# A hybrid attention and mixture-of-experts layer: a residual product moved, down products of two blocks ahead of half a chunk, and new orders at the beginning and the end

**Profile.** One profiled execution on the slowest core, in us unless ns is written; L12 is line 12 of the kernel. 1 busy time (PEld: TensorE's weight loads), 2 busy tenths in 40 slices (PEclk: granted clock), 3 DMA queues, 4 the chain that ended last, 5 costly groups with the idle time before them and its releaser, 6 DMA issues.

```text
span 1119.5 us, 12902 instructions
## 1 busy us (share of the span) xinstructions
PE 1057.5 (94%) x5146; PEld 451.8 (40%) x5146; DVE 279.4 (25%) x640; ACT 172.5 (15%) x285; POOL 8.5 (1%) x29
## 2 busy tenths in 40 slices
PE   9999999999999999999999889888999899988987
PEld 7866676544343434443333232323333232222332
DVE  3643455342222223331211111111111111111111
ACT  3532344300000000000100000000000000000001
POOL 1000000000000000000000000000000000000000
PEclk9999999999999999999999999999999899999999
DMA  9594127799999999999999999999999999999996
GB/s 335 101 367 161 76 97 297 292 412 417 417 423 429 427 429 427 429 430 431 432 432 430 430 430 431 431 430 429 433 431 431 423 431 432 433 431 424 429 429 277
DMA packets 37931, 427.48 MB, mean 382 GB/s; under 512 B 6243, under 2 KB 8388, under 8 KB 17924
## 3 DMA queue, kind: packets, MB, share of 16 engines
q1 hardware_dynamic: 35588, 426.34, 91.4%
q10 hardware_dynamic: 2304, 0.59, 0.2%
HBM read 424.29 MB, written 2.62 MB: 381 GB/s over the span
## 4 chain that ended last, share of the span: by engine, by line
PE 61%; DMA 31%; DVE 5%; issue 1%; ACT 1%; SPq 0%; DVEq 0%; POOL 0%; POOLq 0%
PE bank L1894 21%; DMA store<-in_w_down_dram 18%; PE bank L1944 15%; DMA store<-in_w_gate_up_dram 13%; PE bank L1473 5%; PE bank L1482 4%; PE bank L1672 4%; PE bank L1812 3%; PE bank L1546 2%; PE bank L1874 2%; DVE flow L1327 2%; PE bank L1913 1%; DVE flow L1320 1%; DVE flow L1325 1%; ACT flow L832 1%
## 5 line engine op out<-in xcount | busy, mean ns | idle before, releaser
L1894 PE MATMUL bank<-store,flow 128*64 128x512 f32 x2048 | 452.3, 598 | 11.1 <-DMA store<-in_w_gate_up_dram 10.2
L1894 PEld LDWEIGHTS bank<-store,flow 128*64 128x64 f32 x2048 | 144.7, 138 | 313.3 <-issue 292.9
L1944 PE MATMUL bank<-store,flow 128*64 128x512 f32 x992 | 232.2, 620 | 34.2 <-DMA store<-in_w_down_dram 21.9
L1320 DVE TENSOR_SCALAR flow<-bank 128x512 f32<-128x512 f32 x32 | 22.1, 692 | 605.5 <-PE bank L1894 605.5
L1944 PEld LDWEIGHTS bank<-store,flow 128*64 128x64 f32 x992 | 75.0, 142 | 170.9 <-issue 144.0
L832 ACT ACTIVATE flow<-flow 128x512 f32<-128x512 f32 x32 | 20.2, 630 | 446.9 <-DVE flow L1320 446.9
L1821 PE MATMUL bank<-qkT 64*128 64x512 f32 x248 | 61.8, 615 | 0.0
L1473 PE MATMUL bank<-store 128*128 128x512 f32 x128 | 57.2, 595 | 0.0
L848 ACT COPY qkT<-bank 128x512 f32<-128x512 f32 x31 | 18.1, 585 | 212.8 <-PE bank L1944 212.8
L1482 PE MATMUL bank<-store 128*128 128x256 f32 x192 | 42.7, 380 | 0.8 <-issue 0.8
L1482 PEld LDWEIGHTS bank<-store 128*128 128x128 f32 x192 | 36.2, 190 | 7.1 <-issue 2.4
(11 more groups left out here) (322 smaller groups left out, 634.7 us busy)
## 6 DMA issues: line engine op xcount, KB each, us to landing
store<-in_w_gate_up_dram SPq DMA_DIRECT2D x38, 4096.0 KB, 26.8
store<-in_w_down_dram SPq DMA_DIRECT2D x60, 2048.0 KB, 18.5
store<-in_w_gate_up_dram SPq DMA_DIRECT2D x51, 2048.0 KB, 14.7
store<-in_w_in_dram SPq DMA_DIRECT2D x6, 2048.0 KB, 21.3
store<-in_w_out_dram SPq DMA_DIRECT2D x1, 4096.0 KB, 18.0
store<-in_w_down_dram SPq DMA_DIRECT2D x3, 1024.0 KB, 30.7
store<-in_w_in_dram SPq DMA_DIRECT2D x2, 1024.0 KB, 9.3
store<-in_w_gate_up_dram SPq DMA_DIRECT2D x2, 1024.0 KB, 7.4
```

The source lines that it names most:

```text
L1894: ins = mm(dst[SLOTS * hf:SLOTS * (hf + 1), :], rows[:, c:c + SLOTS], store[:, slot_at(j, odd) + c0:slot_at(j, odd) + c0 + 512], start=Fal ...
L1944: ins = mm(dst[SLOTS * hf:SLOTS * (hf + 1), :], turned[:, c:c + SLOTS], w[:, hf * 512:(hf + 1) * 512], start=f == 0, stop=f == KT - 1)
```

**Old kernel.**

- median of 3 runs: 1122.05 us (1121.31 to 1122.17)
- the profiled execution's own time, its span: 1121.43 us, 1119.5 us
- PE (TensorE matmul) busy: 1057.5 us, 94% of the span
- DVE (VectorE), ACT (ScalarE) busy: 279.4 us, 172.5 us
- HBM read: 424.29 MB, 381 GB/s over the span
- chain that ended last, by engine: PE 61%, DMA 31%, DVE 5%
- first projection piece: two transfers of 1024 KB, median from issue to landing: 9.3 us

**Computes.**

```python
h = x + jnp.concatenate([oa, ob], axis=-1) @ w_out[l]
return h + _moe(_rmsnorm(h, norm2_w), w_router, b_router, w_gate_up, b_gate_up, w_down, b_down)

# _moe: 32 experts, top 4 of each token; each expert's weights are 1024x2048 and 1024x1024
def expert_block(args):
    xblk, e = args
    gu = xblk @ w_gu[e] + b_gu[e]
    gate = jnp.minimum(gu[:, :D_FF], SWIGLU_LIMIT)
    up = jnp.clip(gu[:, D_FF:], -SWIGLU_LIMIT, SWIGLU_LIMIT)
    act = (up + 1.0) * gate * jax.nn.sigmoid(SWIGLU_ALPHA * gate)
    return act @ w_dn[e] + b_dn[e]
```

**Modification.** At the beginning three of nine idle products at the head are dropped, the small `wba` transfer goes from ScalarE's queue to SyncE's, and the first projection unit starts when three of four turned pieces of the input are there, waiting for the fourth at k = 4. The residual product (0, 1) leaves the router's end for block 0. In blocks 0 and 1 the halves of the chunk are made in the order 1, 0, and a down product comes ahead of the second half. In `last_two` two `combine` products go ahead of the last half down product, and the other two follow it directly.

```diff
@@ sync
             sp.dma_start(piece(0)[:, 4:], win[:, 4:, c0:c0 + 512]).then_inc(ld_win[0], 16)
+            sp.wait_ge(consts, 1)
+            sp.dma_start(wba[:, :, 0:2 * HG], win[:, :, C_BA:C_BA + 2 * HG]).then_inc(ld_ba, 16)
@@ scalar
             act.wait_ge(consts, 1)
-            act.dma_start(wba[:, :, 0:2 * HG], win[:, :, C_BA:C_BA + 2 * HG]).then_inc(ld_ba, 16)
@@ vector, sorted_rows
-                for half in range(2):
-                    dve.wait_ge(ch_psum, 16 if chunk == 7 else 2 * chunk + half + 1)
+                for i, half in enumerate((1, 0) if isinstance(chunk, int) and chunk < 2 else (0, 1)):
+                    dve.wait_ge(ch_psum, 16 if chunk == 7 else 2 * chunk + i + 1)
@@ tensor
-            for _ in range(9):
+            for _ in range(6):
                 mm(bank[7][:, 0:S], ones[:], ones[:].unsqueeze(1).to_broadcast([P, 2, P]), start=True, stop=True)
...
                             if u == 1 and (c, k) == (0, 4):
+                                pe.wait_ge(xnT_ready, 2 * T)
                                 pe.wait_ge(ld_win[0], 16)
...
-            pe.wait_ge(xnT_ready, 2 * T)
+            pe.wait_ge(xnT_ready, 2 * T - 1)
             unit(1)
...
             Tally(pe, cnt_psum).mark(ins)
-            add_residual(0, 1)
             gather(0, range(5, KT))
@@ chunk_half
-                if half == 0:
-                    pe.wait_ge(chosen_ready, T * c + T)
+                pe.wait_ge(chosen_ready, T * c + T)
                 if isinstance(c, int) and c == 7:
                     pe.wait_ge(held, half + 1)
                 elif not isinstance(c, int) or c:
-                    pe.wait_ge(xs_ready, 2 * c + (half - 1))
+                    pe.wait_ge(xs_ready, 2 * c)
+                else:
+                    pe.wait_ge(up_step, 2)
@@
             def first_rest():
+                add_residual(0, 1)
+                turn_gates(0)
+                chunk_half(0, 1)
+                turn_act(0)
                 add_residual(1, 0)
-                turn_gates(0)
-                chunk_half(0, 0)
-                turn_act(0)
-                add_residual(1, 1)
                 pe.wait_ge(actT_ready, 1)
                 pe.wait_ge(SGT_ready, 1)
                 down(0, 0)
-                chunk_half(0, 1)
                 down(0, 1)
-                pe.wait_ge(xs_ready, 2)
+                chunk_half(0, 0)
+                pe.wait_ge(xs_ready, 1)
+
+            def second_block():
+                gate_up(1, 1)
+                add_residual(1, 1)
+                pe.wait_ge(y_ready, 1)
+                combine()
+                turn_act(1)
+                chunk_half(1, 1)
+                turn_gates(1)
+                pe.wait_ge(actT_ready, 2)
+                pe.wait_ge(SGT_ready, 2)
+                down(1, 0)
+                chunk_half(1, 0)
+                down(1, 1)
+                pe.wait_ge(xs_ready, 3)
@@ last_two
                 down(b + 1, 0, last_at=slot_at(0, odd))
-                down(b + 1, 1, last_at=slot_at(0, odd))
 
                 pe.wait_ge(y_ready, b + 1)
                 combine(ts=(0,))
+                down(b + 1, 1, last_at=slot_at(0, odd))
+                combine(ts=(1,))
                 pe.wait_ge(SGT_ready, b + 2)
                 pe.wait_ge(y_ready, b + 2)
-                combine(final=True, ts=(0,))
-                combine(ts=(1,))
-                combine(final=True, ts=(1,))
+                combine(final=True)
 
             gate_up(0, 0, beside={3: offsets})
             first_rest()
-            expert_block(1, 1, 1)
+            second_block()
             expert_block(2, 0)
```

**Predicted.** The prediction took the full DMA stream of expert weights (220 to 1107 us), its start, holes and tail to set the end; gains of 1.2, 0.9, 0.5 and 0.4 us sum to 3.0 us, giving 1119.0 us, between 1117.2 and 1120.9.

**Effect.** New time over old: 0.9981, so close to no change.

The changed kernel takes 1120.46 us (median of 20 runs, 1119.47 to 1123.63) against 1122.22 us before (20 runs, 1120.98 to 1124.63). The ratio is 0.9981, 95% interval 0.9974 to 0.9987: 2.1 us faster, between 1.5 and 2.9. The profiled execution has a span of 1117.9 us where it was 1119.5.

The account below looks back on a forecast made before the run.

Parts of the forecast that it names:

- The beginning: At the first projection: a start about 2 us earlier, then a wait for the first weight piece's second half; counted 1.2 us.
- The residual product taken from ahead of the first load: Before the expert-weight stream: moving this product behind the first load's release starts the stream earlier; counted 0.9 us.
- The down products ahead of half a chunk: In the stretch at 418 GB/s: earlier load releases can close holes in the stream, though most stay; counted 0.5 us.
- The end: In the tail: one combine pair (0.9 us) leaves it, the other pushes the last down product by half; counted 0.4 us.
- That TensorE's work counts nothing once the stream runs: From 220 to 1107 us, DMA engines full: TensorE's savings count only where they start the stream earlier; no separate size.
- The rival: Front's lead lost to waits, only moved residual and tail remain, chunk order costs a microsecond: 1122.5 us; no separate chance.

**Why the prediction had the direction and a gain that is too large.**

The main cause of the measured gain is the new beginning: three idle products fewer, the small `wba` transfer on another queue, and a first projection that starts on three of four turned pieces. With it alone the kernel was 1.1 us faster (ratio 0.9990, 0.9981 to 0.9999), and in its trace every load of expert weights issued in blocks 0 and 1, from the first one behind the front on (216.95 for 218.30 us), goes out about 1.35 us earlier, and block 2 starts 1.36 us earlier (270.48 for 271.84 us). With all of the change but the beginning the time was that of before (0.9999, 0.9990 to 1.0008). What each of the three edits of the beginning gives was not separated.

The forecast was 3.0 us; measured were 2.1 us (1.5 to 2.9), or 0.19%, just inside the band of 0.2% that the prediction gave a chance of 0.28, and not beyond it, which it gave 0.68. That the time lies in the forecast range does not bear out the sum: three of its four terms, 1.8 us together, gave 0.1 us (between 1.1 faster and 0.9 slower) in the run that had them without the beginning.

- **The beginning, forecast 1.2 us: held.** The projection could start 2.0 us earlier (10.43 us) and then met the second half of the first weight piece at 12.77 us, as said; 1.38 us of the lead were left at its end.
- **The residual product taken from ahead of the first load, forecast 0.9 us: the step that failed.** The load did go out 0.86 us earlier for it. But the step held that the stream of weights, once begun, absorbs what TensorE does behind it, because the DMA engines read as full from 220 us on. In block 0 it does not: with four more such products (3.5 us) behind the start of the stream the kernel lost 3.0 us, with the same four ahead of it 3.4 us, each about 1.2 us to either side. In the first of these runs the first load went out at 216.01 us, as early as in the changed kernel, but the load behind the first four was issued at 238.36 instead of 235.23 us, 0.32 instead of 3.55 us ahead of the landing before it; it landed 7.75 instead of 4.89 us after that landing, and from 236 to 240 us the DMA engines moved 180 instead of 430 GB/s. The change took one product from ahead of these loads and had one more made in block 1, within the same stretch: from the first load to the start of block 2 it was 53.54 us before and 54.67 us after, so block 2 starts only 1.11 us earlier though the first load goes out 2.24 us earlier. That the single product was paid in full in the time is inferred from the dose of four and from this start of block 2; the move was not timed alone.
- **The down products ahead of half a chunk, forecast 0.5 us by closing holes: not seen, and not excluded.** From 220 to 300 us the changed kernel moved 418 GB/s and so did the kernel before; with the old order put back alone it was 414 GB/s, and the time 0.9986 (0.9977 to 0.9995) beside 0.9981. In block 0 the second load that a down product releases does go out earlier (238.66 for 242.78 us), but it lands 5.47 us after the landing before it, where that was 4.92 us. In block 1 the new order works the other way: the second such load is issued 3.43 instead of 5.54 us ahead of the landing before it, and takes 5.36 instead of 4.91 us from there.
- **The end, forecast 0.4 us: 0.26 us on TensorE, 0.07 us at the last store.** One pair of combines left the tail, but the other pair pushed the last half down product by 0.61 us, more than the half of 0.9 us that was counted. These are single traces; the end alone was not timed.
- **That TensorE's work counts nothing once the stream runs: held where it was tried, after block 13.** With 8.90 us of products added there the time did not change (0.9982 beside 0.9981), although the chain of waits names TensorE for 56% of the span. At that place (606 us) TensorE already waits for weights; between 300 and 600 us nothing was tried.
- **The rival, a kernel a little slower than before, does not add up as it stands.** It lost the lead of the beginning, kept the moved residual product and the tail, 1.3 us, and took 1 us of stalls from the new chunk order; from 1122.05 us that gives 1121.75 us and not 1122.5. The lead of the beginning was not lost.

Left open: beginning alone and all but the beginning add up to 1.2 us where the whole measured 2.1 us (1.5 to 2.9), and taking the beginning out of the changed kernel cost 2.0 us (about 1.2 to either side) where it gave 1.1 us alone. The intervals of the two runs are about 1 us to either side, so the difference can be chance; whether beginning, order and end give some tenths more together was not separated.

**What to carry to other kernels.**

A DMA share of 1.0 over a long stretch does not say that the stream can wait: look at how far ahead of the landing before it each load is issued, and where that lead is less than about one transfer (here 4.89 us) expect that work of the engine that releases the loads can cost time. Moving work from ahead of such a stretch into it is then no gain to count on; taking it away is, as the beginning showed. An added dose of the same work at either place tells the two apart better than a time of the single small move.

**What the runs showed of the hardware.**

Between 850 and 1106 us one core's 16 DMA engines moved 428 GB/s with a share of 1.00. The Trainium skill, page "DMA: Bandwidth & Descriptors", section Specifications, gives 435 GB/s as the ceiling of the fabric to SBUF; this trace agrees within 2%.

The landings are less even than the share tells. By the landings in the traces, a load of 2 MB behind another mostly landed 4.89 us after the one ahead of it; but between 225 and 353 us eight steps of that queue took 5.02 to 6.06 us before, and nine took 5.01 to 5.95 us after, also where a load had been issued 7 to 9 us ahead of the landing before it. The excess over 4.89 us summed to 4.5 us before and 5.3 us after. In that stretch the lead of the changed kernel's landings over those before went from 2.06 us at the first load to 1.34 us, while that of its issues went from 2.24 to 1.12 us. Long steps go with short leads of issue: over the eight traces, the first load left out and up to 353 us, 16 of the 20 loads issued less than 3.6 us ahead of the landing before them took over 5 us from there, 22 of the 49 issued 3.6 to 5 us ahead, and 18 of the 129 issued earlier. Some of the long steps fall beside fetches of instructions (29 packets, 0.48 MB on a queue of their own, about 1.06 us each), others do not; that these cause them was not tested.
